# A decoder layer on eight cores: squares moved to ScalarE, one weight unit's low part made earlier, and three small TensorE steps placed at later quarters

## The chip, the cores and the metric

The kernel runs on the eight cores of one Trainium2 chip, all with one program. Each core has TensorE (matrix products into PSUM banks), VectorE, ScalarE, GpSimd and the queue of SyncE, which issues the transfers from memory. The metric is the device time of the slowest core, in microseconds (us). The kernel before took 430.28 us in the median of three runs.

## The reference

One layer of a hybrid decoder on 512 tokens of 1024 channels: RMS norm, a large input projection, three token mixers side by side (gated delta rule, short convolution, forgetting attention), sigmoid gates, an output projection, a convolutional gated MLP, and a last RMS norm. Cut to what the change touches:

```
def rmsnorm(x, g):
    xf = x.astype(jnp.float32)
    y = xf * lax.rsqrt(jnp.mean(xf * xf, axis=-1, keepdims=True) + EPS)
    return (y * g.astype(jnp.float32)).astype(x.dtype)

proj = xn @ w_in
qkv_a, z_a, beta_logit, a_logit, bch, qkv_c, f_logit, gate_logits = split_cols(proj)
qkv_a = jax.nn.silu(causal_dwconv(qkv_a, conv_qkv))
beta = jax.nn.sigmoid(beta_logit)
g = -jnp.exp(a_log) * jax.nn.softplus(a_logit + dt_bias)
```

`beta_logit`, `a_logit` and `f_logit` are twelve columns of the projection in all, here called the narrow products.

## The kernel before, in words

**Tiling.** Each core works on a window of 512 tokens that ends with its own 64, and computes the keys and values of the whole window. The input `x_in` lies channel-major: eight blocks of 128 channels by 512 tokens. The norm is applied late. The matrix products run on `x * gain`, and the row of 1 / rms (`rms_row`) is multiplied in when a product is read out of its bank.

**Split operands.** A float32 product is made of three products of float32r parts: high x high, low x high and high x low (lines 475 to 477). For the input, ScalarE writes the high part `xg_h` (L944) and VectorE the low part `xg_l` (L1338). For the weights, a *piece* of 128 output columns comes in two halves of 128x512; ScalarE casts each half to `w_h` (L937, called `hi`), and VectorE subtracts to get `w_l` (L1308 for the first half, `lo_first`; L1315 for the second, `lo_second`). There are two places for pieces, used in turn, so the high part of piece p waits until TensorE has used piece p - 2.

**The first eight units.** `unit(a, p, ...)` multiplies one piece with all tokens: 24 matmuls, in four quarters of six; `gaps(q)` may put a small step ahead of quarter q. Units 0 to 7 are the four key heads and the four value heads. Units 0 and 1 go to the banks `gb`, the later ones to the two banks `acc`. Small steps between their quarters (function `early_gap`):

- `norm_sums` (L542): column sums of the squares, 16 tiny matmuls, after `xsum_ok` of VectorE.
- `norm_row` (L548): spreads the diagonal of 1 / rms to a row, after `diag_ok` of VectorE.
- `narrow_columns` (L561, L562): the twelve narrow columns, 16 matmuls 512 wide.
- `narrow_turn` (L569): turns them to token-major, after ScalarE's copy `nar_ok`.
- `square_sums` (L554): sums of squares of a key head.

**The squares.** Of the eight blocks of `x_in`, GpSimd squares the first four (L1196, two instructions of two blocks) and adds two and two (L1199); ScalarE squares the last four (L950). VectorE adds ScalarE's (L1344), then both sums (L1346), which gives `xsum_ok`.

**VectorE's loop over the units** (its order is that of the program text): `scaled(u)` reads the bank times `rms_row` (L1366); `lo_first(u+2)`; `silu(u-1)` (L1380); `lo_second(u+2)`; `taps(u)`, three steps of the convolution (L1358) after ScalarE's first tap (L984). After unit 2 it does `softplus_a` (from L1389) on the narrow products, after unit 3 a chain of 18 small steps, after unit 5 the norms of the keys, which GpSimd turns into row operands for TensorE (L618).

**ScalarE's loop**: the second half of a piece's high part, the first tap, the squares of a key head (L976), the first half of the next piece, then the tanh (L998). The copy of the narrow products (L1001) stands behind the tanh of unit 0 and waits for `narrow_columns`.

**Warm-up.** While the first transfers are under way TensorE multiplies zeros (L608): `WARM` matmuls of float32, each of which the trace shows as two instructions.

**Transfers.** SyncE fetches the weights in halves of 1 MB into a ring. A buffer is fetched again when both parts of its pieces are made. The fetch of the masks waits for `norm_sums`.

Of the kernel before, what the change touches and what calls it, by code (L numbers as in the profile page):

```python
# [20 lines left out]
ALU = mybir.AluOpType  # L21
# [29 lines left out]
WARM = 4  # L51
# [80 lines left out]
for _n, _w in (("g1", KT), ("g2", KT), ("conv_qkv", 3 * H * 4), ("conv_sc", H * 3), ("conv_ffn", KF * 2 * 3),  # L132
# [11 lines left out]
    "xsq_pool": "GpSimd: squares, twice, the first half's added, high part of the narrow weights", "xsq_act": "squares by ScalarE",  # L144
# [47 lines left out]
def build(nc, xT, xres_d, consts, masks_d, amask_d, params, w_small, gf_d, wstream, out):  # L192
    ctx = ExitStack()
    with ctx:
# [24 lines left out]
        ws = sb("ws", [P, KT, NARROW])  # L219
# [253 lines left out]
        def _(pe):  # L473
# [113 lines left out]
            def early_gap(u):  # L587
                def gap(q):
                    if u == 1 and q == 2:
                        norm_sums()  # L590
                    if u == 2 and q == 0:
                        norm_row()
                    if u == 2 and q == 2:
                        narrow_columns()
                    if u == 3 and q == 2:
                        narrow_turn()
# [332 lines left out]
        def _(act):  # L929
# [17 lines left out]
            for hf in range(2):  # L947
                hi(1, hf)
            for k in (4, 6):
                act.activation(x_sq[:, k:k + 2, :], x_in[:, k:k + 2, :], ACT.Square).then_inc(sig["xsq_act"], 1)  # L950
# [27 lines left out]
            for u in range(2 * H):  # L978
# [20 lines left out]
                if u == 0:  # L999
# [186 lines left out]
        def _(pool):  # L1186
# [7 lines left out]
            for c in (0, 1):  # L1194
                pool.wait_ge(xin[c], 16)
                pool.tensor_tensor(x_sq[:, 2 * c:2 * c + 2, :], x_in[:, 2 * c:2 * c + 2, :], x_in[:, 2 * c:2 * c + 2, :],  # L1196
                                   ALU.mult).then_inc(sig["xsq_pool"], 1)
            pool.wait_ge(sig["xsq_pool"], 2)
            pool.tensor_tensor(x_sq[:, 0:2, :], x_sq[:, 0:2, :], x_sq[:, 2:4, :], ALU.add).then_inc(sig["xsq_pool"], 1)  # L1199
            pool.wait_ge(sig["ws_in"], 16)  # L1200
            high = ws2[:, :, 0:NARROW]
            pool.tensor_copy(high, ws[:, :, :]).then_inc(sig["xsq_pool"], 1)
            pool.wait_ge(sig["xsq_pool"], 4)
# [92 lines left out]
        def _(dve):  # L1296
# [21 lines left out]
            def lo(p):  # L1318
                lo_first(p)
                lo_second(p)  # L1320
# [22 lines left out]
            dve.wait_ge(sig["xsq_act"], 2)  # L1343
            link(dve.tensor_tensor(x_sq[:, 4:6, :], x_sq[:, 4:6, :], x_sq[:, 6:8, :], ALU.add))  # L1344
            dve.wait_ge(sig["xsq_pool"], 3)
            dve.tensor_tensor(x_sq[:, 0:2, :], x_sq[:, 0:2, :], x_sq[:, 4:6, :], ALU.add).then_inc(sig["xsum_ok"], 1)  # L1346
            dve.wait_ge(sig["rstat_mm"], 1)
# [131 lines left out]
            for u in range(2 * H):  # L1479
                scaled(u)  # L1480
                lo_first(u + 2)
# [5 lines left out]
                lo_second(u + 2)  # L1487
# [393 lines left out]
```

## Time and profile before

| what | us |
|---|---|
| median of 3 runs | 430.28 (430.17 to 446.89) |
| profiled execution | 429.38 |
| its span on the slowest core | 427.6 |
| busy TensorE / VectorE / ScalarE / GpSimd | 396.5 / 287.0 / 179.8 / 135.0 |

A profiled execution comes from the hardware; its own time is 1.8 us over its span, which is the time around the first and last instruction. The spans of the eight cores lie between 424.4 and 427.6 us. A group row gives the number of instructions, busy time, mean length, and the idle time just ahead of them with what ended it. In a timeline row the first number is the start, the second the length, and the brackets hold the idle time ahead of the instruction and who ended it. TensorE's rows are modelled, so a busy TensorE is not one at its peak: at either level of its clock the distance between starts is what a matmul costs.

### The profile page before, as it was taken

The page shows a single profiled execution, that of the slowest core. Times are in us where ns is not written, and L with a number is a line of the kernel's source. Part 1 is how long each engine was busy: PE and PEld are TensorE (multiplying, and loading weights), DVE is VectorE, ACT ScalarE, POOL GpSimd, SP SyncE. Part 2 cuts the span into 40 slices and gives each one's busy share as a digit, 9 for nine tenths or more (in the row PEclk, how much of TensorE's full clock was granted, in tenths as well). Part 3 has the DMA queues.
Part 4 walks back from the last instruction along what each step waited for, and adds up shares of the span by engine and source line. Part 5 has one row for each costly group of instructions (what it writes and reads, how often), then busy time and mean ns, then how long its engine had stood idle before and what let it go on. Part 6 is the DMA issues. An engine that isn't in the chain of part 4 may idle for free.

```text
span 427.6 us, 6219 instructions; the slowest of 8 cores (424.4 to 427.6 us)
## 1 busy us (share of the span) xinstructions
PE 396.5 (93%) x2254; PEld 322.2 (75%) x2254; DVE 287.0 (67%) x620; ACT 179.8 (42%) x368; POOL 135.0 (32%) x122
## 2 busy tenths in 40 slices
PE   5889999689999999899989799999989999999992
PEld 2666888568888888678868588854569999999860
DVE  2955999995457755857849667365662635389995
ACT  3612544332352437666756367612520000035661
POOL 2410012245743265759966468500000000000000
PEclk9598999999999999999989699999999999999997
DMA  7998222022071205874558455599878888898600
GB/s 203 287 338 292 99 100 98 0 100 98 2 246 51 98 2 197 264 241 182 202 170 273 156 188 193 206 297 329 292 267 310 287 294 295 294 287 303 240 0 25
DMA packets 13095, 83.41 MB, mean 195 GB/s; under 512 B 1542, under 2 KB 1798, under 8 KB 3594
## 3 DMA queue, kind: packets, MB, share of 16 engines
q1 hardware_dynamic: 13066, 83.02, 57.5%
q8 instruction: 18, 0.29, 0.3%
q14 instruction: 11, 0.09, 0.1%
HBM read 82.76 MB, written 0.26 MB: 194 GB/s over the span
## 4 chain that ended last, share of the span: by engine, by line
PE 68%; DVE 18%; POOL 6%; issue 3%; ACT 2%; DMA 2%; SPq 0%; DVEq 0%; ACTq 0%; POOLq 0%
PE acc L901 18%; PE acc L529 5%; PE acc L505 4%; PE acc L506 4%; PE acc L507 4%; PE acc L475 4%; PE acc L477 4%; PE acc L476 4%; DVE w_l L1308 3%; POOL w_l L1190 3%; PE gb L921 3%; PE gb L922 2%; DVE cy L1358 2%; PE gb L675 2%; DMA x_in<-xT_in 2%
## 5 line engine op out<-in xcount | busy, mean ns | idle before, releaser
L937 ACT CAST w_h<-ring 128x512 fp32r<-128x512 f32 x148 | 89.1, 620 | 84.6 <-PE acc L507 39.4
L1190 POOL TENSOR_TENSOR w_l<-ring,w_h 128x512 fp32r<-128x512 f32 x52 | 73.5, 1417 | 51.0 <-ACT w_h L937 50.6
L1308 DVE TENSOR_TENSOR w_l<-ring,w_h 128x512 fp32r<-128x512 f32 x66 | 59.5, 906 | 33.8 <-ACT w_h L937 33.5
L901 PE MATMUL acc<-r,ring 128*128 128x128 f32 x576 | 65.5, 275 | 0.0
L901 PEld LDWEIGHTS acc<-r,ring 128*128 128x128 f32 x576 | 64.9, 192 | 0.0
L505 PE MATMUL acc<-w_h,xw_h 128*128 128x512 f32 x96 | 44.7, 465 | 6.9 <-DVE w_l L1308 4.6
L475 PE MATMUL acc<-xg_h,w_h 128*128 128x512 f32 x112 | 47.2, 421 | 2.1 <-DVE w_l L1308 2.1
L477 PE MATMUL acc<-xg_h,w_l 128*128 128x512 f32 x112 | 44.5, 397 | 0.0
L476 PE MATMUL acc<-xg_l,w_h 128*128 128x512 f32 x112 | 44.4, 396 | 0.0
L506 PE MATMUL acc<-w_l,xw_h 128*128 128x512 f32 x96 | 39.2, 408 | 0.0
L507 PE MATMUL acc<-w_h,xw_l 128*128 128x512 f32 x96 | 39.1, 407 | 0.0
L1264 POOL TENSOR_TENSOR olev<-lt,msk 128x256 f32<-128x256 f32 x24 | 21.1, 881 | 27.3 <-DVE lt L1469 19.8
L505 PEld LDWEIGHTS acc<-w_h,xw_h 128*128 128x128 f32 x96 | 19.0, 198 | 12.6 <-DVE w_l L1308 5.1
L1171 ACT ACTIVATE yth<-yc 128x128 f32<-128x128 f32 x11 | 3.4, 312 | 58.6 <-DVE yc L1732 58.6
L475 PEld LDWEIGHTS acc<-xg_h,w_h 128*128 128x128 f32 x112 | 21.4, 191 | 6.5 <-DVE w_l L1308 2.9
L477 PEld LDWEIGHTS acc<-xg_h,w_l 128*128 128x128 f32 x112 | 21.3, 191 | 4.9
L476 PEld LDWEIGHTS acc<-xg_l,w_h 128*128 128x128 f32 x112 | 21.4, 191 | 3.4
L1723 DVE TENSOR_TENSOR u_sb<-acc,rf_row 128x264 f32<-128x264 f32 x11 | 4.7, 430 | 27.0 <-PE acc L901 18.7
L507 PEld LDWEIGHTS acc<-w_h,xw_l 128*128 128x128 f32 x96 | 18.7, 195 | 4.7
L506 PEld LDWEIGHTS acc<-w_l,xw_h 128*128 128x128 f32 x96 | 18.9, 197 | 3.3 <-issue 1.0
L1358 DVE SCALAR_TENSOR_TENSOR cy<-yq,prm,cy 128x511 f32<-128x511 f32 (+2 forms) x24 | 19.0, 791 | 0.6
L675 PEld LDWEIGHTS gb<-xi,olev 128*128 128x128 f32 x96 | 14.8, 196 | 3.5 <-issue 1.5
(323 smaller groups left out, 745.1 us busy)
## 6 DMA issues: line engine op xcount, KB each, us to landing
ring<-wstream_in SPq DMA_DIRECT2D x65, 1024.0 KB, 5.5
rows_ring<-wstream_in SPq DMA_DIRECT2D x5, 1024.0 KB, 6.3
xw_ring<-wstream_in SPq DMA_DIRECT2D x4, 1024.0 KB, 6.3
x_in<-xT_in SPq DMA_DIRECT2D x4, 512.0 KB, 9.2
ring<-wstream_in SPq DMA_DIRECT2D x2, 512.0 KB, 9.7
msk<-masks_in SPq DMA_DIRECT2D x1, 832.0 KB, 16.6
xres<-xres_in SPq DMA_DIRECT2D x1, 264.0 KB
gf<-gf_in SPq DMA_DIRECT2D x1, 264.0 KB
```

The costliest lines, as they stand in the source:

```text
L475: pe.matmul(o, wh, xh, start=start, stop=False)
L476: pe.matmul(o, wh, xl, start=False, stop=False)
L477: return pe.matmul(o, wl, xh, start=False, stop=stop)
L505: pe.matmul(o, xh[:, k, :], h, start=k == 0, stop=False)
L506: pe.matmul(o, xh[:, k, :], l, start=False, stop=False)
L507: pe.matmul(o, xl[:, k, :], h, start=False, stop=k == KT - 1).then_inc(sig["w_used"], 1)
L675: mm = pe.matmul(gb[0][:, P * i:P * i + P], olev[lev % 2][:, i, :], interleaved(xi, lev, i), start=True, stop=True)
L901: mm = pe.matmul(acc[a % 2][:, c:c + P], w[:, at_w:at_w + P], r32[:, k * ROWS:k * ROWS + P], start=k == 0, stop=k == KT - 1)
L937: act.copy(high_of(p, hf), piece_raw(p, hf)).then_inc(sig["hi_ok"], 1)
L1190: pool.tensor_tensor(low_of(p, 1), piece_raw(p, 1), high_of(p, 1).bitcast(F32), ALU.subtract)\
L1308: dve.tensor_tensor(low_of(p, 0), piece_raw(p, 0), high_of(p, 0).bitcast(F32), ALU.subtract)\
L1358: return dve.scalar_tensor_tensor(out=y[:, back:n], in0=x[:, 0:n - back], scalar=tap, in1=y[:, back:n], op0=ALU.mult, op1=ALU.add)
```

## The change

The diff does five things.

1. `WARM` goes from 4 to 7.
2. ScalarE makes all squares, in four instructions of two blocks; those of the first four blocks come ahead of the high part of piece 1. GpSimd makes none and adds none. VectorE makes the first four blocks' addition, so it has three additions in place of two.
3. `lo(2)`, both low halves of unit 2's piece, moves on VectorE from the loop (behind `scaled(0)`) to the place ahead of the wait for `rstat_mm`, the column sums.
4. `norm_sums` goes from quarter 2 to quarter 3 of unit 1, `norm_row` from quarter 0 to quarter 2 of unit 2, `narrow_columns` from quarter 2 of unit 2 to quarter 0 of unit 3, `narrow_turn` from quarter 2 of unit 3 to quarter 0 of unit 4.
5. ScalarE's copy of the narrow products goes from behind the tanh of unit 0 to behind that of unit 1.

```
@@ early_gap
-                    if u == 1 and q == 2:
+                    if u == 1 and q == 3:
                         norm_sums()
-                    if u == 2 and q == 0:
+                    if u == 2 and q == 2:
                         norm_row()
-                    if u == 2 and q == 2:
+                    if u == 3 and q == 0:
                         narrow_columns()
-                    if u == 3 and q == 2:
+                    if u == 4 and q == 0:
                         narrow_turn()
@@ ScalarE
-            for hf in range(2):
-                hi(1, hf)
-            for k in (4, 6):
+            for k in (0, 2, 4, 6):
+                if k == 4:
+                    for hf in range(2):
+                        hi(1, hf)
                 act.activation(x_sq[:, k:k + 2, :], x_in[:, k:k + 2, :], ACT.Square).then_inc(sig["xsq_act"], 1)
...
-                if u == 0:
+                if u == 1:
                     act.wait_ge(sig["nar_mm"], 1)
@@ GpSimd
-            for c in (0, 1):
-                pool.wait_ge(xin[c], 16)
-                pool.tensor_tensor(x_sq[:, 2 * c:2 * c + 2, :], x_in[:, 2 * c:2 * c + 2, :], x_in[:, 2 * c:2 * c + 2, :],
-                                   ALU.mult).then_inc(sig["xsq_pool"], 1)
-            pool.wait_ge(sig["xsq_pool"], 2)
-            pool.tensor_tensor(x_sq[:, 0:2, :], x_sq[:, 0:2, :], x_sq[:, 2:4, :], ALU.add).then_inc(sig["xsq_pool"], 1)
@@ VectorE
             dve.wait_ge(sig["xsq_act"], 2)
+            dve.tensor_tensor(x_sq[:, 0:2, :], x_sq[:, 0:2, :], x_sq[:, 2:4, :], ALU.add)
+            dve.wait_ge(sig["xsq_act"], 4)
             link(dve.tensor_tensor(x_sq[:, 4:6, :], x_sq[:, 4:6, :], x_sq[:, 6:8, :], ALU.add))
-            dve.wait_ge(sig["xsq_pool"], 3)
             dve.tensor_tensor(x_sq[:, 0:2, :], x_sq[:, 0:2, :], x_sq[:, 4:6, :], ALU.add).then_inc(sig["xsum_ok"], 1)
+            lo(2)
             dve.wait_ge(sig["rstat_mm"], 1)
...
                 scaled(u)
-                lo_first(u + 2)
+                if u:
+                    lo_first(u + 2)
```

VectorE, from the addition of all squares to unit 1's read-out, before (`w_l0<-ring1` is the low part of unit 2's piece):

```order
L1346 TENSOR_TENSOR x_sq<-x_sq 128x1024 [waits xsq_pool,v_chain]
L1348 TENSOR_SCALAR col<-fb0 128x4 [waits rstat_mm]
...
L1354 COPY rms_row<-fb1 128x512 [waits rown_mm]
L1366 TENSOR_TENSOR yq0<-gb0,rms_row 128x512 [waits w_used,v_chain]
L1308 TENSOR_TENSOR w_l0<-ring1,w_h0 128x512 [waits hi_ok]
L1315 TENSOR_TENSOR w_l0<-ring1,w_h0 128x512 [waits hi_ok]
L1358 SCALAR_TENSOR_TENSOR cy0<-yq0,prm,cy0 128x511 [waits qy_tap]
```

The same place now:

```order
L1342 TENSOR_TENSOR x_sq<-x_sq 128x1024 [waits v_chain]
L1303 TENSOR_TENSOR w_l0<-ring1,w_h0 128x512 [waits hi_ok]
L1310 TENSOR_TENSOR w_l0<-ring1,w_h0 128x512 [waits hi_ok]
L1345 TENSOR_SCALAR col<-fb0 128x4 [waits rstat_mm]
...
L1351 COPY rms_row<-fb1 128x512 [waits rown_mm]
L1363 TENSOR_TENSOR yq0<-gb0,rms_row 128x512 [waits w_used,v_chain]
L1355 SCALAR_TENSOR_TENSOR cy0<-yq0,prm,cy0 128x511 [waits qy_tap]
```

The two subtractions that unit 2 needs now stand ahead of the wait for the column sums.

ScalarE, from the first tap of unit 0 to that of unit 1, before (`w_h1<-ring1` is the second half of unit 3's piece):

```order
L984 ACTIVATE cy0<-yq0,prm 128x512 [waits acc_free0]
L998 ACTIVATE yq0<-cy0 128x512 [waits qy_ok]
L1001 COPY nar<-fb2 24x512 [waits nar_mm]
L937 CAST w_h1<-ring1 128x512 [waits w_used,ring_in1]
L984 ACTIVATE cy1<-yq1,prm 128x512 [waits acc_free1]
```

And now, up to the copy:

```order
L985 ACTIVATE cy0<-yq0,prm 128x512 [waits acc_free0]
L999 ACTIVATE yq0<-cy0 128x512 [waits qy_ok]
L937 CAST w_h1<-ring1 128x512 [waits w_used,ring_in1]
L985 ACTIVATE cy1<-yq1,prm 128x512 [waits acc_free1]
L977 ACTIVATE sq<-kv 128x512 [waits q_done]
L937 CAST w_h0<-ring2 128x512 [waits w_used,ring_in2]
L999 ACTIVATE yq1<-cy1 128x512 [waits qy_ok]
L1002 COPY nar<-fb2 24x512 [waits nar_mm]
```

Four instructions that feed units 1, 3 and 4 no longer stand behind the wait for the narrow products.

## Rows read from the trace of the kernel before

**Rows 1.** The page: its head, and TensorE's clock in 40 slices.
```profile
span 427.6 us, 6219 instructions; the slowest of 8 cores (424.4 to 427.6 us)
...
PEclk9598999999999999999989699999999999999997
```
**Rows 2.** Waits, 0 to 75 us: engine, line, releaser, total, times, longest (us).
```profile
DVE w_l L1315 <- ACT w_h L937: 5.2, 2, 4.9
...
ACT nar L1001 <- PE fb L562: 4.9, 1, 4.9
```
**Rows 3.** Timeline of VectorE, 11 to 52 us.
```profile
11.20 4.77 DVE L1338 SCALAR_TENSOR_TENSOR xg_l<-x_in,prm,xg_h 128x512 fp32r<-128x512 f32 x2 [0.32 <-ACT xg_h L944]
...
21.60 1.23 DVE L1346 TENSOR_TENSOR x_sq<-x_sq 128x1024 f32<-128x1024 f32 x1
...
26.07 0.16 DVE L1348 TENSOR_SCALAR col<-fb 128x4 f32<-128x4 f32 x1 [3.25 <-PE fb L542]
...
31.29 0.69 DVE L1366 TENSOR_TENSOR yq<-gb,rms_row 128x512 f32<-128x512 f32 x1
...
33.10 2.32 DVE L1358 SCALAR_TENSOR_TENSOR cy<-yq,prm,cy 128x511 f32<-128x511 f32 x3
35.33 0.69 DVE L1366 TENSOR_TENSOR yq<-gb,rms_row 128x512 f32<-128x512 f32 x1
...
42.10 0.69 DVE L1315 TENSOR_TENSOR w_l<-ring,w_h 128x512 fp32r<-128x512 f32 x1 [4.89 <-ACT w_h L937]
...
49.61 0.20 DVE L1389 TENSOR_TENSOR lg<-fb,col 128x48 f32<-128x48 f32 x1
...
51.29 0.69 DVE L1366 TENSOR_TENSOR yq<-acc,rms_row 128x512 f32<-128x512 f32 x1 [0.76 <-PE acc L477]
```
**Rows 4.** Timeline of ScalarE, 12 to 43 us.
```profile
12.76 2.56 ACT L944 ACTIVATE xg_h<-x_in,prm 128x512 fp32r<-128x512 f32 x4 [0.47 <-DMA x_in<-xT_in]
...
16.81 1.14 ACT L937 CAST w_h<-ring 128x512 fp32r<-128x512 f32 x2 [1.49 <-DMA ring<-wstream_in]
17.86 2.00 ACT L950 ACTIVATE x_sq<-x_in 128x1024 f32<-128x1024 f32 x2
...
32.01 0.72 ACT L984 ACTIVATE cy<-yq,prm 128x512 f32<-128x512 f32 x1 [6.95 <-DVE yq L1366]
...
40.98 0.58 ACT L1001 COPY nar<-fb 24x512 f32<-24x512 f32 x1 [4.89 <-PE fb L562]
```
**Rows 5.** Timeline of TensorE, 1 to 48 us.
```profile
1.32 6.25 PE L608 MATMUL fb<-nar 128*128 128x512 f32 x8 [1.32 <-POOL nar L1193]
...
24.20 1.84 PE L542 MATMUL fb<-cst,x_sq 128*128 128x1 f32 x16
...
29.40 1.12 PE L548 MATMUL fb<-diag,cst 128*128 128x512 f32 x2 [0.53 <-DVE diag L1351]
...
32.63 0.50 PE L475 MATMUL acc<-xg_h,w_h 128*128 128x512 f32 x1 [2.11 <-DVE w_l L1308]
...
47.23 1.06 PE L569 MATMUL fb<-cst,nar 24*128 24x12 f32 x8
```
**Rows 6.** Timeline of GpSimd: the addition of the first four blocks' squares.
```profile
12.71 2.71 POOL L1199 TENSOR_TENSOR x_sq<-x_sq 128x1024 f32<-128x1024 f32 x1
```
**Rows 7.** The input's low part, L1338: shortest, median and longest ns, first and last start.
```profile
L1338 DVE SCALAR_TENSOR_TENSOR xg_l<-x_in,prm,xg_h x8: 740/741/2870, 7.9 to 18.5; 128x512 fp32r<-128x512 f32 x8
```
**Rows 8.** The chain that ended last: two of units 0 and 1's matmuls (start, us).
```profile
19.43 0.43 PE gb L476
...
22.54 0.23 PE gb L476
```
**Rows 9.** Busy time by stretch; behind POOL's: granted clock, DMA share, GB/s.
```profile
32.00:36.00 4.00, 3.37 (x10) 2.68 (x11) 3.93 (x7) 1.28 (x2) 0.00 (x0) 0.72 1.04 332
```
**Rows 10.** L645 (key products, chunks 0 to 3), of core 2 and then core 3.
```profile
L645 PE MATMUL gb<-kb,kv x32: 270/275/377, 85.5 to 230.3; 128*128 128x128 f32 x32
...
L645 PE MATMUL gb<-kb,kv x32: 270/275/377, 83.9 to 228.6; 128*128 128x128 f32 x32
```

More of the change, by code:

```diff
@@ L50 @@
 KD = 4
-WARM = 4
+WARM = 7
 RING = 7
@@ L143 @@
     "warm_ok": "zeros to warm up on", "v_chain": "VectorE's own: links of chains of small steps",
-    "xsq_pool": "GpSimd: squares, twice, the first half's added, high part of the narrow weights", "xsq_act": "squares by ScalarE",
+    "wsh_ok": "high part of the narrow weights", "xsq_act": "squares by ScalarE",
     "xsum_ok": "all squares added to two tiles",
@@ L1193, in _ @@
             pool.memset(nar[:, :], 0.0).then_inc(sig["warm_ok"], 1)
-            for c in (0, 1):
-                pool.wait_ge(xin[c], 16)
-                pool.tensor_tensor(x_sq[:, 2 * c:2 * c + 2, :], x_in[:, 2 * c:2 * c + 2, :], x_in[:, 2 * c:2 * c + 2, :],
-                                   ALU.mult).then_inc(sig["xsq_pool"], 1)
-            pool.wait_ge(sig["xsq_pool"], 2)
-            pool.tensor_tensor(x_sq[:, 0:2, :], x_sq[:, 0:2, :], x_sq[:, 2:4, :], ALU.add).then_inc(sig["xsq_pool"], 1)
             pool.wait_ge(sig["ws_in"], 16)
             high = ws2[:, :, 0:NARROW]
-            pool.tensor_copy(high, ws[:, :, :]).then_inc(sig["xsq_pool"], 1)
-            pool.wait_ge(sig["xsq_pool"], 4)
+            pool.tensor_copy(high, ws[:, :, :]).then_inc(sig["wsh_ok"], 1)
+            pool.wait_ge(sig["wsh_ok"], 1)
             pool.tensor_tensor(ws2[:, :, NARROW:], ws[:, :, :], high.bitcast(F32), ALU.subtract).then_inc(sig["ws2_ok"], 1)
@@ L1486, in _ @@
                     silu(u - 1)
-                lo_second(u + 2)
+                if u:
+                    lo_second(u + 2)
                 if u == 2 * H - 1:
```

## The prediction

> **What bounds the kernel now.** I read the page first, then the waits of the first 75 us, then the timelines of the engines there. The head of the page gives a span of 427.6 us on the slowest core, core 2, which all rows below are of where nothing else is said; the clock line shows a half-rate slice early on, a part of one after 32 us, and some behind 210 us [rows 1]. The change only touches the first 50 us. There the longest wait that VectorE has in its loop is 4.9 us for a high half from ScalarE, and ScalarE's own is 4.9 us for the narrow products [rows 2]. The timelines show that it is one stall: ScalarE's tanh of unit 0 is done, the copy of the narrow products stands next and waits until 40.98, and only behind it is the high half cast that VectorE's L1315 needs at 42.10 [rows 3, 4]. TensorE reaches the narrow products late because unit 2 cannot start before 32.63: its low part is made on VectorE behind the first read-out, which waits for the norm row [rows 3, 5]. So the path is squares, sums, norm row, read-out, low part of unit 2, narrow products, copy, high half, VectorE's loop. Behind 42 us VectorE runs with one idle time of 0.76 us up to unit 3's read-out at 51.29 [rows 3]; VectorE carries the path from there to the first chunk.
>
> **Does a gain at 50 us reach the end?** Core 3 starts the first chunk's key products 1.6 us ahead of core 2 (83.9 to 85.5) and the last chunk's 1.7 us ahead (228.6 to 230.3) [rows 10]. The 144.8 us between are the same on both, so work and transfers behind the first chunk follow it one to one, and I carry the gain through at its full size.
>
> **The change, part by part**, on core 2. Distances between matmuls are 0.23 us at the upper level of the clock and 0.43 at the lower [rows 8].
>
> *Squares off GpSimd.* The input's low part takes 740 ns where it is alone and up to 2870 ns; the two at 11.20 take 4.77 us, and GpSimd's additions and squares lie in that time [rows 3, 6, 7]. With GpSimd idle I take 740 each, though the trace shows no run without GpSimd at that place: the bounds are 740 and what stands there now. ScalarE ends the high parts at 12.76 + 2.56 = 15.32 [rows 4], so the last low part ends at about 16.1, not 19.2, and unit 0 at 16.1 + 3 x 0.23 = 16.8 if the clock is at its upper level [rows 8]. By the Trainium skill's page GPSIMD Engine Reference, Specifications, GpSimd shares its SBUF interfaces with VectorE; the trace agrees, with the 2870 against 740 ns.
>
> *Squares on ScalarE.* Two more instructions of 1.0 us each (two take 2.00) [rows 4] run at 15.35 to 17.35, of which 1.49 us were idle, waiting for the weights at 16.81. The two casts of piece 1 follow at 17.35 to 18.4, half a microsecond late, and the last two squares end at 20.4. VectorE's low halves of piece 1 come at 17.95 to 19.15, an us earlier than now because the input's low part is done. Then three additions of 1.25 (1.23 in its row; the second waits for 20.4): 20.4 + 2 x 1.25 = 22.95. Now the sum is ready at 21.60 + 1.23 = 22.83 [rows 3]. So the sums themselves gain nothing; the extra squares cost 0.1 us.
>
> *Quarter 3 for the column sums.* Unit 1 starts at 18.65 and has 18 matmuls ahead of them, 18 x 0.23 = 4.1: 22.8, just when the sum is ready. They run 22.95 to 24.85 by their 1.84 us; now they end at 26.04 [rows 5]. Six matmuls more, 1.4 us, end unit 1 at 26.3.
>
> *Low part of unit 2 early, norm row at quarter 2.* VectorE makes the two halves at 22.95 to 24.2, inside its wait for the sums, at no cost. So unit 2 starts at 26.3, with no stall where 2.11 us stand now. Twelve matmuls, 2.75 us, put the norm row at 29.05. Its diagonal needs 29.40 - 26.07 = 3.33 us from the sums [rows 3, 5], so it is ready at 28.2: TensorE no longer waits for it, it waits for TensorE, 0.85 us. From the norm row to the read-out of unit 0 it is 31.29 - 29.40 = 1.9: 30.95 against 31.29. Behind the read-out stood two low halves that covered ScalarE's first tap (from 31.29 to 33.10 three instructions, 0.6 apart). They are gone; the tap is bare: 0.72 + 0.03 for the start, then 2.23 for the three taps [rows 3, 4]. Unit 1's read-out starts at 30.95 + 0.72 + 0.75 + 2.23 = 34.65 against 35.33. **Term one: -0.7.**
>
> *Narrow products at unit 3.* The norm row takes 1.12, so TensorE ends unit 2 at 30.2 + 2.75 = 32.95. Unit 3 could not start then: its first low half comes behind unit 1's read-out, at 35.9. The 16 narrow matmuls, 16 x 0.23 = 3.7 us, fill just that hole and end at 36.65. The copy stands behind tanh 1, so ScalarE casts the second half of piece 3 at 35.4 and VectorE's L1315 finds it made. **Term two: -4.9**, the whole of that wait [rows 3]. What is late next is unit 3's first small step, the square sums of key head 0: silu at 35.85 to 36.5, square to 37.2. TensorE waits 0.5 us, sums for 0.95 (half of the 1.84 for half as many), and runs unit 3's 24 matmuls from 38.15 to 43.65.
>
> *Narrow turn at unit 4.* It runs at 43.65 to 44.7 by its 1.06 [rows 5]. VectorE arrives at softplus after two rounds of 4 x 0.6 + 2.23 at 43.95 and waits 0.8 us for it. Now it comes at 49.61 without that wait, but waits 0.76 behind it for unit 3 [rows 3]. Unit 3 is done long before, so the one takes the place of the other: **term three: 0.0**, and with softplus' 0.9 (51.29 - 0.76 - 49.61) unit 3's read-out starts at 45.65 where now it is 51.29. The sum is **-5.6**.
>
> *Warm-up.* Eight instructions take 6.25 us and end at 7.57 [rows 5]; then TensorE is idle until unit 0, and a matmul of unit 0 still costs 0.43 at 19.43, against 0.23 at 22.54 [rows 8]. Six more instructions reach about 10 us at 0.43 each, where unit 0 starts, and 12.7 at the mean of 0.78 of the eight, which would still be hidden, as unit 0's end hangs on the low parts. Alone it gives little, since unit 0 follows the input's low parts; but at 0.43 unit 0 would end past 20.3 and the sums come 1.5 us later. The clock granted behind holes is what the trace leaves open. It was 0.72 in 32 to 36, behind the stall that ends at 32.63 [rows 5, 9]. In the new order a hole of 1.8 us stays between unit 0 (16.8) and unit 1 (18.65). If the clock falls in unit 1 for as long as it did in that stretch, eight matmuls cost 0.2 more, less 0.2 that the wait for the sum hides: -4.2 in place of -5.6. Eight cores have eight chances for it and the slowest counts, so I take the middle, **-5**. The Trainium skill, TensorE: Matmul & The Clock Gate, What's actually happening, says that the throttled clock is the default and activity releases it. By that rule the holes that go are worth something of their own; the hole after unit 0 speaks for the smaller gain.
>
> **How it stands to the time.** The profiled execution took 429.38 us, 1.8 over its span, and the median run 430.28, 0.9 over it. 429.38 - 5.0 = 424.4, and 0.9 for the median: **425.2 us** forecast, with its own range of 423.8 to 427.2 (the small end for one fallen clock and a start that moves less).
>
> **Rivals.**
>
> *The clock stays low through units 1 and 2* (slower than before). Up to the norm row 36 matmuls stand on the path, unit 1's 24 and half of unit 2. At 0.43 each costs 0.2 more: 7.2 us. The read-outs then move by +7.2 - 5.6 = +1.6: 431.9. It decides from 28 slow matmuls on. For it: unit 0's matmul at 19.43 ran so before, and the new order puts all norm steps behind more matmuls than the old. Against it: the clock was back at 22.54 with unit 1 under way, and the new order has fewer holes than the old. Chance 0.07.
>
> *The gain is taken back later* by something that the first 90 us don't show: the weight stream, which a faster start asks for earlier while the first transfers still run at 332 GB/s and a DMA share of 1.04 [rows 9], or GpSimd's row operands. Half of it gone gives 428. Core 3 against core 2 speaks against it, though by 1.6 us only and not by 5. Chance 0.12.
>
> *The input's low part stays slow*, because transfers into the same memory slow it and not GpSimd. Then unit 1 starts an us later than I have it and VectorE's added 1.25 us of addition lie on the path: sums ready at 24.1, which costs 1.2: 426.4 to 427. Against it: the median of the eight is 741 ns [rows 7] while the transfers run all through. Chance 0.05.
>
> *More than the sum*: the half-rate slices behind 210 us [rows 1] fall otherwise when the stalls there are met 5 us earlier. Every 8 matmuls that get the upper level give 1.6 us: 421 to 423. Chance 0.08.
>
> The forecast has the other 0.68. The range of 422.3 to 429.3 takes in the forecast's, the lost-half case and part of the last, and leaves out the slow end and the far end of the gains, not over 2 in 10. Two per cent, 8.6 us, is about what a measurement of this kernel tells from no change. Faster by that would be under 421.7: 0.05. Slower, above 438.9: 0.02. Within: 0.93.
>
> **What would show it.** In the profile after: L1333 (the input's low part) at 740 ns throughout; unit 0 over at about 17; column sums ending near 24.9; unit 2 without a stall near 26.3; narrow products at 33 to 36.7; no wait of VectorE for a high half at 36 to 42; unit 3's read-out at 45.7; L645 first at 79.9 to 81.3. A granted clock under 1 at 20 to 24 marks the smaller gain. It is wrong if ScalarE, now with 2 us more ahead of piece 1, delays unit 1 on a core whose weights land early, if a wait for the copy of the narrow products shows at unit 4, or if L645 is early and the end is not.

## The result, and the profile after

| | before | after |
|---|---|---|
| median of 8 executions | 430.02 us | 425.19 us |
| ratio, with 95% interval | | 0.9888 [0.987, 0.9907] |
| the profiled execution's own time | 429.38 us | 425.27 us |
| its spans, core by core | 424.4 to 427.6 us | 417.8 to 423.4 us |
| its mean span over the 8 cores | 426.4 us | 421.55 us |

The change takes 4.8 us off, where 5 were forecast (425.2 us). The comparisons leave executions out in which one die is disturbed. The page of the profile after is of core 0, now the slowest; its head and clock line are:

```profile
span 423.4 us, 6230 instructions; the slowest of 8 cores (417.8 to 423.4 us)
...
PEclk9999899999999999999999699999999999999997
```

Against [rows 1] the half-rate slice early on is gone: slice five, at 42 to 53 us, has 8 tenths. To read the steps one by one I compare core 2 with core 2. First its VectorE timeline after (start in us, duration of one or of the group, engine, line, operation, output<-input, shapes, and in brackets the idle time ahead and what ended it), which answers to [rows 3]:

```profile
21.67 1.30 DVE L1342 TENSOR_TENSOR x_sq<-x_sq 128x1024 f32<-128x1024 f32 x1
...
25.06 0.16 DVE L1345 TENSOR_SCALAR col<-fb 128x4 f32<-128x4 f32 x1 [0.90 <-PE fb L542]
...
30.88 0.69 DVE L1363 TENSOR_TENSOR yq<-gb,rms_row 128x512 f32<-128x512 f32 x1
32.36 2.32 DVE L1355 SCALAR_TENSOR_TENSOR cy<-yq,prm,cy 128x511 f32<-128x511 f32 x3 [0.79 <-ACT cy L985]
34.60 0.68 DVE L1363 TENSOR_TENSOR yq<-gb,rms_row 128x512 f32<-128x512 f32 x1
...
36.40 0.69 DVE L1310 TENSOR_TENSOR w_l<-ring,w_h 128x512 fp32r<-128x512 f32 x1
...
39.23 0.69 DVE L1363 TENSOR_TENSOR yq<-acc,rms_row 128x512 f32<-128x512 f32 x1
...
44.87 0.21 DVE L1386 TENSOR_TENSOR lg<-fb,col 128x48 f32<-128x48 f32 x1 [0.91 <-PE fb L569]
...
45.70 0.68 DVE L1363 TENSOR_TENSOR yq<-acc,rms_row 128x512 f32<-128x512 f32 x1
```

The four L1363 are the read-outs of units 0 to 3. The second low half of unit 3's piece (L1310, 36.40) has no bracket: it and what follows run without the wait of 4.9 us for ScalarE's high half that stood in [rows 2, 3]. What is left is 0.79 for the bare first tap and 0.91 for the narrow turn, both forecast.

Not all of those 4.9 us were the order of the steps. In the kernel before, five cores (0, 2, 5, 6 and 7) have a clock of 0.50 for 3.4 us near 33 us, behind the stall ahead of unit 2, and wait 4.9 us. The three others have none there and wait 3.3, as core 3:

```profile
40.55 0.69 DVE L1315 TENSOR_TENSOR w_l<-ring,w_h 128x512 fp32r<-128x512 f32 x1 [3.29 <-ACT w_h L937]
```

So 1.6 of the 4.9 us go with this fall of the clock.

The TensorE timeline of the same core, which answers to [rows 5]:

```profile
18.72 0.49 PE L475 MATMUL gb<-xg_h,w_h 128*128 128x512 f32 x1 [1.08 <-DVE w_l L1303]
...
23.11 1.92 PE L542 MATMUL fb<-cst,x_sq 128*128 128x1 f32 x16
...
29.09 1.02 PE L548 MATMUL fb<-diag,cst 128*128 128x512 f32 x2
...
37.20 1.05 PE L554 MATMUL fb<-cst,sq 128*128 128x1 f32 x8 [0.64 <-ACT sq L977]
...
43.77 1.06 PE L569 MATMUL fb<-cst,nar 24*128 24x12 f32 x8
44.76 1.05 PE L554 MATMUL fb<-cst,sq 128*128 128x1 f32 x8
```

Unit 1 starts at 18.72 and unit 2 has no row of a stall: its first matmul comes at 26.36, behind unit 1's last. The norm row is at 29.09, the narrow products fill the hole ahead of unit 3, and behind unit 1's start a wait of 0.64 for the square is all that is left, where 2.11 us stood ahead of unit 2.

| core 2, start in us | before | forecast | after |
|---|---|---|---|
| read-out, unit 0 | 31.29 | 30.95 | 30.88 |
| read-out, unit 1 | 35.33 | 34.65 | 34.60 |
| read-out, unit 3 | 51.29 | 45.65 | 45.70 |
| L645, first chunk | 85.5 | 79.9 to 81.3 | 79.7 |
| L645, last chunk | 230.3 | | 225.9 |
| span | 427.6 | | 422.1 |

The two starts of L645 come from this group of instructions by line, of core 2 (shortest, median and longest ns, then first and last start), to hold against [rows 10]:

```profile
L645 PE MATMUL gb<-kb,kv x32: 270/275/377, 79.7 to 225.9; 128*128 128x128 f32 x32
```

Over the eight cores the means move in the same way: unit 3's read-out from 50.62 to 45.15, the first chunk from 84.78 to 79.79, the column sums' start from 24.14 to 22.56. That splits the 5.0 us at the first chunk in three. The column sums start 1.6 us earlier. The way from them to the first chunk takes 59.6 us before and 56.5 after on cores where the clock does not fall on it, 3.1 less. The rest, 0.3, is the clock: before, a fall makes this way 1.6 us longer on five cores, and after, one elsewhere makes it up to 1.2 longer on five. From the first chunk to the end the mean is 341.6 us before and 341.8 after, so nothing is gained or lost there.

**What was not forecast** is where the clock falls. Before, all eight cores had a stretch at the lower level in the first 45 us. After, none has. Instead five cores (0, 3, 4, 6 and 7) fall to 0.50 for 3.4 us near 46 us. The stretches of core 0 and, in the last row, core 2 (columns: us, busy time and count of TensorE, its weight loads, VectorE, ScalarE, GpSimd; granted clock, DMA share, GB/s):

```profile
44.00:48.00 4.00, 4.00 (x24) 3.49 (x23) 3.00 (x10) 1.86 (x3) 0.00 (x0) 0.85 0.12 47
48.00:52.00 4.00, 4.00 (x14) 3.12 (x14) 2.85 (x5) 1.85 (x6) 0.00 (x0) 0.72 0.60 178
```

```profile
48.00:52.00 4.00, 4.00 (x23) 3.42 (x22) 3.72 (x11) 2.51 (x7) 0.00 (x0) 1.00 0.48 129
```

Core 0 gets 14 matmuls done where core 2 gets 23. TensorE is busy 4.00 of 4.00 us in each row, so its busy time does not tell this slowdown; the count beside it and the clock do. Downstream, VectorE on core 0 then waits for the small exponentials behind unit 3's taps, and on core 2 it does not (0.73 to 1.08 us on the five cores):

```profile
51.90 0.18 DVE L1396 TENSOR_SCALAR bet<-bet 128x16 f32<-128x16 f32 x1 [1.08 <-ACT spu L963]
```

The way from the column sums to the first chunk shows the price on a core: 57.3 to 57.7 us on the five, 56.5 or 56.6 on the other three.

### The profile page after: what moved, and what is told of

Read it like the earlier page. It is cut to its first block, busy times and chain, and to the rows that moved or that the text cites. A ratio compares the mean times of both kernels' runs of the same rounds, so it can differ in the third digit from the quotient of the medians.

```text
span 423.4 us, 6230 instructions; the slowest of 8 cores (417.8 to 423.4 us)
## 1 busy us (share of the span) xinstructions
PE 394.6 (93%) x2260; PEld 319.5 (75%) x2260; DVE 285.8 (68%) x621; ACT 181.0 (43%) x370; POOL 128.6 (30%) x119
## 4 chain that ended last, share of the span: by engine, by line
PE 66%; DVE 18%; POOL 6%; ACT 3%; DMA 3%; issue 3%; SPq 1%; DVEq 0%; ACTq 0%; POOLq 0%
PE acc L901 19%; PE acc L529 5%; PE acc L505 4%; DVE w_l L1303 4%; PE acc L506 4%; PE acc L507 4%; PE acc L475 4%; PE acc L476 3%; PE acc L477 3%; DVE cy L1355 3%; POOL w_l L1191 3%; DMA x_in<-xT_in 3%; PE gb L921 3%; PE gb L922 2%; PE gb L675 2%
## 5 line engine op out<-in xcount | busy, mean ns | idle before, releaser
L1303 DVE TENSOR_TENSOR w_l<-ring,w_h 128x512 fp32r<-128x512 f32 x66 | 61.1, 931 | 35.9 <-ACT w_h L937 35.6
L505 PEld LDWEIGHTS acc<-w_h,xw_h 128*128 128x128 f32 x96 | 18.7, 195 | 14.2 <-DVE w_l L1303 7.1
L476 PEld LDWEIGHTS acc<-xg_l,w_h 128*128 128x128 f32 x112 | 21.6, 193 | 3.7 <-issue 0.2
L1722 DVE TENSOR_TENSOR u_sb<-acc,rf_row 128x264 f32<-128x264 f32 x11 | 4.7, 430 | 27.0 <-PE acc L901 18.7
```

The source lines that it names most:

```text
L476: pe.matmul(o, wh, xl, start=False, stop=False)
L505: pe.matmul(o, xh[:, k, :], h, start=k == 0, stop=False)
L1303: dve.tensor_tensor(low_of(p, 0), piece_raw(p, 0), high_of(p, 0).bitcast(F32), ALU.subtract)\
```

## The experiments

The theory is the forecast's path: squares, sums, low part of unit 2, narrow products, copy, high half, VectorE. The rivals are a clock that pays or takes back part of it, and a gain that one part of the change makes alone. Medians near each other are told apart by the mean span over the eight cores, averaged over the same executions as the ratio; ± is its standard error. The last column is of the profiled execution, the range over its cores.

| kernel | median us, all executions | ratio to before | mean core span | first L645 behind the column sums |
|---|---|---|---|---|
| before | 430.02 | | 425.26 to 425.66 | 59.6 to 61.3 |
| after, both times | 425.19, 424.10 | 0.9888, 0.9874 | 420.86 ± 0.15 | 56.5 to 57.7 |
| four warm-up matmul groups | 424.74 | 0.9892 [0.9879, 0.9905] | 420.71 ± 0.26 | 56.5 to 57.7 |
| squares back on GpSimd | 427.65 | 0.9952 [0.9935, 0.9969] | 423.31 ± 0.23 | 56.4 to 57.6 |
| low part of unit 2 in the loop, norm row at quarter 0 | 430.57 | 1.0013 [0.9999, 1.0027] | 425.88 ± 0.21 | 62.2 to 63.8 |
| copy behind tanh 0 | 428.06 | 0.9948 [0.9931, 0.9965] | 423.71 ± 0.22 | 59.4 to 61.4 |
| before, narrow steps moved | 430.11 | 1.0022 [1.0009, 1.0034] | 426.42 ± 0.17 | 60.0 to 62.6 |
| before, squares moved | 428.96 | 0.9988 [0.9971, 1.0004] | 424.75 ± 0.16 | 59.7 to 62.2 |
| after, narrow turn at quarter 3, both times | 423.79, 424.44 | 0.9868, 0.9875 | 419.99 ± 0.41, 420.73 ± 0.12; together 420.36 ± 0.24 | 56.1 to 56.3 |
| after, square sums at quarter 2 | 424.88 | 0.9892 [0.9873, 0.9911] | 420.42 ± 0.34 | 56.5 to 56.6 |
| after, exponentials first | 425.81 | 0.9902 [0.9877, 0.9927] | 420.74 ± 0.20 | 56.5 to 56.6 |
| after, both low parts early | 424.15 | 0.9875 [0.9851, 0.9898] | 419.94 ± 0.25 | 55.2 to 56.9 |

### The warm-up

```diff
-WARM = 7
+WARM = 4
```

> The changed kernel with WARM back at 4. Theory: three warm-up matmuls fewer leave TensorE idle from 7.6 to about 10.8 us, its granted clock falls to 0.50 before or in unit 0 as in the kernel before, unit 0 ends past 20 us where it now ends at 17.9, the column sums (L542) start near 24.7 in place of 21.1 to 23.5, and all behind moves by 1.0 to 1.5 us: 426.2 to 426.7. Rival: unit 0 hangs on the input's low parts and not on the clock, so the warm-up is worth nothing here: 425.2, column sums where they are now.

The time is that of after. The clock does fall: on six of eight cores for 3.4 us from 9.4 to 12 us on, under unit 0. Core 4's stretches with four groups, then core 4 of the kernel before:

```profile
10.00:14.00 4.00, 3.49 (x8) 2.79 (x9) 3.29 (x6) 3.58 (x6) 0.00 (x0) 0.57 1.04 286
14.00:18.00 4.00, 3.83 (x18) 2.83 (x16) 2.60 (x5) 4.00 (x7) 0.00 (x0) 1.00 0.99 312
```

```profile
14.00:18.00 4.00, 2.87 (x7) 1.61 (x6) 4.00 (x5) 2.08 (x4) 1.53 (x1) 0.50 0.99 270
```

In the first, the clock is back at 1.00 while unit 0 still hangs on its low parts, and the column sums start at 21.6 to 22.6, where after's mean is 22.56. So the longer warm-up does keep that fall away, and it is worth nothing measurable; my price of 1.5 us for it falls, and the rival of this run stands. Before, the low clock lasted longer, 10.2 us on four cores from 9.4 to 12 us on, and reached into unit 1. Whether GpSimd's work had to do with that, the next run asks.

### Squares back on GpSimd

```diff
 (GpSimd)
+for c in (0, 1):
+    pool.tensor_tensor(x_sq[..2c:2c+2..], x_in, x_in, ALU.mult)
+pool.tensor_tensor(x_sq[:, 0:2, :], x_sq[:, 0:2, :], x_sq[:, 2:4, :], ALU.add)
 (ScalarE)
-for k in (0, 2, 4, 6): (hi(1, hf) ahead of k == 4)
+for hf in range(2): hi(1, hf)
+for k in (4, 6):
 (VectorE: two additions, not three)
```

> The changed kernel with the first four blocks' squares and their addition back on GpSimd, and two additions on VectorE in place of three. Theory: the input's low part (L1333 in the changed kernel) takes up to 2.9 us again while GpSimd works, 740 ns behind it; its last one ends near 19.2 in place of 16.7; unit 1 starts near 20 and the column sums near 24, about 1 us later than now: 426.0 to 426.4. Rival A: transfers slow the low part, then it shows long instructions in both kernels, which the changed kernel's 744 to 752 ns already speak against. Rival B: the sums wait for the additions, not for unit 1, and since the addition that VectorE saves gives 1.25 us back, nothing is lost: 425.2.

Undoing this part costs 2.4 us in mean span, half of the whole gain, where about 1 us was expected here and the forecast had the sums gain nothing by it. The input's low part (duration shortest, median, longest, ns) with GpSimd at work on core 5, and below it core 0 of after:

```profile
L1339 DVE SCALAR_TENSOR_TENSOR xg_l<-x_in,prm,xg_h x8: 737/740/2853, 7.8 to 18.7; 128x512 fp32r<-128x512 f32 x8
```

```profile
L1333 DVE SCALAR_TENSOR_TENSOR xg_l<-x_in,prm,xg_h x8: 744/746/752, 8.1 to 16.0; 128x512 fp32r<-128x512 f32 x8
```

The transfers keep the same share of the DMA engines in both (0.99 to 1.03 in each stretch of 4 us from 8 to 20 us, core 0), and the long instructions stand only beside GpSimd's, so it is GpSimd that stretches VectorE's instruction. The Trainium skill, GPSIMD Engine Reference, Specifications, has the two engines share their SBUF interfaces; the trace agrees, with 2853 against 752 ns as the longest. The last low part starts at 18.7 in place of 16.0, unit 0 ends late, and the clock falls at 14 to 16 us on seven of eight cores, for 3.4 us on five of them and 6.8 on two. The column sums start at 25.26 in the mean, 2.7 later, and the way from them to the first chunk is that of after. VectorE's wait for them, core 5 (longest wait last):

```profile
DVE col L1350 <- PE fb L543: 4.2, 1, 4.2
```

The column sums stand behind 18 matmuls of unit 1 in this order, and behind 12 in the kernel before, so unit 1's late and slow start reaches them here with six matmuls more behind it. How the 2.7 us divide between late low parts and the slow clock behind them is not separated.

### The low part of unit 2 in the loop, norm row at quarter 0 of unit 2

```diff
-            lo(2)
-    if u:
-        lo_first(u + 2)          (and lo_second)
+    lo_first(u + 2)
 ...
-                    if u == 2 and q == 2:
+                    if u == 2 and q == 0:
```

> The changed kernel with unit 2's low part back behind the first read-out, and the norm row back at quarter 0 of unit 2 (at quarter 2 it would wait for itself). Theory: TensorE stalls again between units 1 and 2, which starts near 31.9 in place of 26.7; the narrow products start near 37.5, the narrow turn near 48.8, and VectorE waits 4.5 us at softplus in place of 0.9: 428 to 429. Rival: VectorE's loop has slack there, the two halves cost only their 1.2 us: 426.4.

Expected 428 to 429 us, with 3.6 more of waiting at softplus; measured +5.0 in mean span. With these two steps undone, which have to go together, the whole change is worth nothing. TensorE, VectorE and a stretch of core 2:

```profile
31.91 0.80 PE L475 MATMUL acc<-xg_h,w_h 128*128 128x512 f32 x1 [2.11 <-DVE w_l L1303]
...
45.36 0.69 DVE L1310 TENSOR_TENSOR w_l<-ring,w_h 128x512 fp32r<-128x512 f32 x1 [2.92 <-ACT w_h L937]
...
51.56 0.21 DVE L1385 TENSOR_TENSOR lg<-fb,col 128x48 f32<-128x48 f32 x1 [3.25 <-PE fb L569]
...
32.00:36.00 4.00, 4.00 (x10) 3.13 (x11) 3.93 (x7) 1.29 (x4) 0.00 (x0) 0.50 0.99 345
```

The stall of 2.11 ahead of unit 2 is back to the hundredth, with one of 1.88 ahead of the norm row (1.86 to 1.88 on all cores; 0.53 in [rows 5]). The second comes from the norm row's place, so the run does not price the low part by itself. The wait at softplus is 3.25 us where 4.5 was expected, and in its stead the wait for the high half is back with 2.92, because the copy behind tanh 1 now waits for the narrow products. At 27.6 to 31.1 us the clock falls to 0.50 on all eight cores, and the time follows how long it stays there. Unit 3's read-out stands 27.6 to 27.7 us behind the column sums on the two cores with 3.4 us of it, 28.3 to 29.0 on the five with 6.8 and 29.9 on the one with 10.2, against 22.6 in after. That the 1.4 us over the expectation are this clock fits these numbers; no run has these stalls without it. The Trainium skill, TensorE: Matmul & The Clock Gate, What's actually happening, says that activity releases the throttle; the trace agrees in its direction, since unit 2's matmuls run at 1.00 in after, where nothing halts ahead of them.

### The copy behind tanh 0

```diff
-                if u == 1:
+                if u == 0:
```

> The changed kernel with ScalarE's copy of the narrow products back behind the tanh of unit 0 (the narrow products themselves stay at unit 3). Theory: the second half of piece 3 is cast 1.9 us later, the square of key head 0 too, so TensorE starts unit 3 1.8 us later and VectorE gets to softplus as much later: 426.5 to 427. This splits the 4.9 us of the stall: if this comes to under 2 us, most of it was that the narrow products came late, not that the copy stood in front. Rival: the copy's place is the whole of it: 430.

Expected +1.8, measured +2.8. ScalarE, TensorE and a stretch, of core 3:

```profile
36.01 0.57 ACT L1002 COPY nar<-fb 24x512 f32<-24x512 f32 x1 [1.25 <-PE fb L562]
...
38.30 1.05 PE L554 MATMUL fb<-cst,sq 128*128 128x1 f32 x8 [2.33 <-ACT sq L977]
...
40.00:44.00 4.00, 4.00 (x13) 3.12 (x13) 3.93 (x8) 2.49 (x5) 0.00 (x0) 0.66 0.82 296
```

ScalarE waits 1.25 us for the products, its next casts and squares are late by that, and TensorE stands still for 2.33 us ahead of unit 3. The hole is the same on all cores. Behind it the clock falls at 38 to 40 us on seven of eight cores, and once more at 48 to 50 on four of them. The wait was expected; the fall is what the sum left out. On core 7, where the clock stays up there, unit 3's read-out stands 24.3 us behind the column sums, 1.7 more than the 22.6 in after, and that is the sum; on the seven others it stands 25.9 to 27.5 behind. The copy's place behind tanh 1 is thus needed for the gain.

### The kernel before with the narrow steps moved alone

```diff
-                    if u == 2 and q == 2:
+                    if u == 3 and q == 0:          (narrow products)
-                    if u == 3 and q == 2:
+                    if u == 4 and q == 0:          (narrow turn)
-                if u == 0:
+                if u == 1:                         (copy)
```

> The kernel before with only the narrow products at quarter 0 of unit 3, their turn at quarter 0 of unit 4 and ScalarE's copy behind the tanh of unit 1. Theory: VectorE's wait of 4.9 us for the high half goes, but unit 2 still starts near 32.6 us, so units 2, the narrow products and unit 3 in a row put the narrow turn near 50 to 51 and VectorE waits 6 us for it at softplus: nothing is gained, 429.5 to 431. Rival: the narrow products' place is the whole stall by itself: 425.

No gain: 1.2 us slower in mean span than before. VectorE of core 3:

```profile
45.62 0.69 DVE L1315 TENSOR_TENSOR w_l<-ring,w_h 128x512 fp32r<-128x512 f32 x1 [2.73 <-ACT w_h L937]
...
51.81 0.21 DVE L1389 TENSOR_TENSOR lg<-fb,col 128x48 f32<-128x48 f32 x1 [3.25 <-PE fb L569]
```

The wait for the high half was expected to go and only gets smaller (2.73; 1.4 on the two cores whose clock does not fall at 32 to 34 us), since the copy still waits for the products. Of the 6 us expected at softplus 3.25 come. Unit 2 still stalls for 2.11 us on every core. Moving the small steps out of the way has not helped while unit 2 itself stalls.

### The kernel before with the squares moved alone

```diff
 (ScalarE)
+for k in (0, 2, 4, 6): (hi(1, hf) ahead of k == 4)
 (GpSimd)
-squares and addition
 (VectorE)
+dve.tensor_tensor(x_sq[:, 0:2, :], x_sq[:, 0:2, :], x_sq[:, 2:4, :], ALU.add)
```

> The kernel before with only the squares moved: ScalarE makes all, GpSimd none, VectorE adds one time more; four warm-up matmuls, all else as before. Theory: the input's low part takes 740 ns throughout and unit 0 is no longer held up, as the undoing of it in the changed kernel cost 2.4 us: column sums 1 to 2.4 us earlier, all behind follows, 427.3 to 428.8. Rival: with the column sums at quarter 2 TensorE comes to them ahead of the additions, which end at 22.9 as before, so only about 1 us is gained: 428.7.

0.9 us faster in mean span, the rival's size. TensorE of core 2:

```profile
22.51 1.92 PE L542 MATMUL fb<-cst,x_sq 128*128 128x1 f32 x16 [1.28 <-DVE x_sq L1342]
...
31.84 0.73 PE L475 MATMUL acc<-xg_h,w_h 128*128 128x512 f32 x1 [2.11 <-DVE w_l L1303]
```

The column sums start 1.8 us earlier (22.4 in the mean, against 24.14). TensorE now reaches them 1.3 us before the sum is ready (1.27 to 1.36 on the eight cores), as the rival has it. Behind this hole the clock falls at 24 to 26 us on seven of eight cores, and on five of them again at 31 to 33, behind unit 2's stall, which is still there. The way from the column sums to the first chunk is 61.4 us in the mean, against 60.6 before, so 0.8 of the 1.8 us are lost on it. It goes with the falls: 59.7 us on the one core without one there, 60.5 on the two with one, 62.0 to 62.2 on the five with two. The squares are worth 0.9 us alone and 2.4 as the last part. The difference has these two pieces: at the column sums they give 1.8 and not 2.7, and behind them the clock takes 0.8 back.

### Why the clock falls near 46 us: turn and square sums apart

After has the narrow turn (eight matmuls of 12 columns) and the square sums of key head 1 (eight of one column) in a row for 2.1 us at the start of unit 4, without a hole. Two edits separate them:

```diff
-                    if u == 4 and q == 0:
+                    if u == 3 and q == 3:          (narrow turn)
```

> The changed kernel with the narrow turn at quarter 3 of unit 3 in place of quarter 0 of unit 4. Theory: ScalarE's copy is done at 40.9 us and quarter 3 starts near 42.8, so TensorE doesn't wait; VectorE's wait of 0.9 us at softplus goes. The turn then no longer stands right ahead of the square sums of unit 4, both of which are tiny matmuls in which TensorE does little; if it is this run of them that lets the granted clock fall near 46 us on five of eight cores, the clock stays at 1.00 there and VectorE's wait of 0.7 to 1.1 us for the small exponentials goes too: 0.9 to 1.8 us less, 423.4 to 424.3. Rival: the clock falls for the hole ahead of unit 3 (0.6 us), then the low stretch stays and only 0.9 is gained: 424.3.

> The version with the narrow turn at quarter 3 of unit 3 once more, since its first time stood on four executions. If the wait of 0.9 us at softplus and the low stretch near 46 us are on the path, the mean core span is again near 420.0, under the changed kernel's 420.8 to 420.9, and no core shows a low clock between 40 and 55 us. If the first result was chance, the mean is 420.8 or more.

```diff
-    if 3 <= u < H + 3 and q == (2 if u == H + 2 else 0):
+    if 3 <= u < H + 3 and q == (2 if u in (4, H + 2) else 0):
```

> The changed kernel with the square sums of key head 1 at quarter 2 of unit 4 in place of quarter 0, behind which they stood right after the narrow turn. Theory: nothing waits for them early, so this changes only what TensorE does in one go: the low stretch near 46 us goes or gets rare, with it the wait for the small exponentials: 0.7 to 1.1 us less on the cores that had it, 424.2 to 425. Rival: the low stretch has another cause and stays: 425.2, low at 45 to 50 on about half of the cores.

Either edit removes the fall: no core of 16 with the turn earlier, and none of 8 with the sums later, has a low stretch at 40 to 55 us. In the kernel after it is five of eight, and three of eight in the second run of it. Core 3, which falls in after, with the turn earlier:

```profile
48.00:52.00 4.00, 4.00 (x23) 3.45 (x23) 3.43 (x14) 2.25 (x6) 0.00 (x0) 1.00 0.70 256
```

So it is these two steps in a row that the fall needs here; the hole of 0.64 us ahead of unit 3 stands in all of these kernels. What the fall is worth shows on the way from the column sums to the first chunk. With the sums later it is 56.5 or 56.6 us on all eight cores, as on the cores of after that do not fall, against 57.3 to 57.7 on those that do: 0.8 to 1.2 us on such a core. With the turn earlier it is 56.1 to 56.3 on all 16 cores, so of the 0.9 us at softplus 0.3 come through; unit 3's read-out then waits 0.3 us for TensorE.

In the whole time little of this is seen. With the turn earlier the first four executions gave a mean span of 419.99 ± 0.41, near the 420.0 of the theory, and the repeat 420.73 ± 0.12, which is nearer to what was named for chance (420.8 or more). Together they give 420.36 ± 0.24, and the sums later 420.42 ± 0.34, against 420.86 ± 0.15 of after (11 executions): half a microsecond, within the noise of both.

The repeat of after, for a reference:

> The changed kernel once more, beside the two others on one chip, for the mean core span and for how often the clock falls near 46 us. Every theory expects 425.2 and a mean core span of 420.9 (before: 425.3 to 425.5).

It gives 424.10 us with 0.9874 [0.9855, 0.9893], the same gain within the noise, and a mean span of 420.80 ± 0.10.

### The small exponentials ahead of the cast

```diff
+                if u == 3: (small exponentials)
                 if 0 < u < 2 * H - 1:
                     hi(u + 3, 0)
```

> The changed kernel with ScalarE's three small exponentials ahead of the first half of piece 6 in place of behind it. Theory: VectorE's wait of 0.7 to 1.1 us behind unit 3 comes from ScalarE's wait for TensorE's unit 4, which the low stretch near 46 us lengthens; with the exponentials ahead of that cast the low stretch stays but costs VectorE nothing: 424.2 to 424.7. Rival: TensorE itself carries the path there; then the wait shows up at unit 4's read-out and nothing is gained: 425.2.

In the whole time no gain shows: 420.74 ± 0.20 against 420.86 ± 0.15. Two of eight cores, 1 and 7, still fall at 45 to 48 us. But on both the wait is gone and the first chunk starts 56.5 and 56.6 us behind the column sums, as where nothing falls. Core 1, whose clock is low from 48.1 to 51.5 us:

```profile
51.76 0.17 DVE L1396 TENSOR_SCALAR bet<-bet 128x16 f32<-128x16 f32 x1
```

So the theory holds up to the first chunk: the fall reaches VectorE only through ScalarE's order, and it costs nothing there once that is changed. In the mean of eight cores that would be 0.4 to 0.7 us, by the three and five fallen cores in the two traces of after; 0.1 ± 0.25 was measured, so whether it reaches the end stays open.

### One step further

The narrow turn earlier, and piece 3's high and low parts made ahead of the loop in VectorE's wait for the norm row (1.73 us on core 2 of after), with head 0's square sums at quarter 1:

```diff
+            hi(3, 1)                       (ScalarE, ahead of its loop)
+            lo(3)                          (VectorE, ahead of the wait for the norm row)
-                if u:
+                if u > 1:                  (ScalarE hi, VectorE lo_first, lo_second)
-... q == (2 if u == H + 2 else 0):
+... q == (2 if u == H + 2 else 1 if u == 3 else 0):
-                    if u == 4 and q == 0:
+                    if u == 3 and q == 3:
```

> The version with the narrow turn at quarter 3 of unit 3, and besides: both halves of unit 3's piece cast on ScalarE ahead of its loop and their low parts made on VectorE in its wait of 1.7 us for the norm row; the square sums of key head 0 at quarter 1 of unit 3. Theory: TensorE runs from unit 2 to unit 3 without its hole of 0.6 us, VectorE has two halves less in its loop; both get to unit 3's read-out 0.5 to 1.0 us earlier than that version: mean core span 419.0 to 419.5, time about 423. Rival: the turn and the square sums now stand close enough again that the clock falls there: low stretch at 38 to 50 us and no gain.

The norm row's wait and unit 3's read-out, core 0:

```profile
28.54 0.69 DVE L1353 COPY rms_row<-fb 128x512 f32<-128x512 f32 x1 [0.56 <-PE fb L548]
...
42.54 0.69 DVE L1365 TENSOR_TENSOR yq<-acc,rms_row 128x512 f32<-128x512 f32 x1 [0.29 <-PE acc L477]
```

The wait is filled (0.56 is left of it) and the first chunk starts 55.2 or 55.3 us behind the column sums on seven of eight cores, one less than with the turn alone; on core 1, whose clock falls at 27 us, it is 56.9. No core falls at 38 to 50 us, against the rival. At the end 419.94 ± 0.25 in mean span is 0.9 ± 0.3 under after, and short of the 419.0 to 419.5 expected. Against the turn alone the 0.4 us are within the noise. It has the lowest mean span of the versions, and its median, 424.15, is not told apart from after's.

## Why the prediction came out as it did

**Unit 0 and the squares.** The low part takes 739 to 754 ns on all cores, 740 forecast. Unit 0 ends later than forecast on core 2: TensorE's idle time ahead of unit 1 began at 17.64, not at 16.8. Unit 1 starts at 18.72 (forecast 18.65), the column sums at 23.11 (22.95), the norm row at 29.09 (29.05). The price of the squares was a step that failed. The text says "the sums themselves gain nothing" and allows 1.2 us in a rival; undoing them costs 2.4 us. I compared when the sum of squares is ready, 22.83 and 22.95, and this holds (22.97 measured). What I left out of their price is that the new order puts the column sums behind six more matmuls of unit 1, so that unit 1's start, late and at a low clock with GpSimd at work, decides: the sums start at 24.14 in the mean before, 25.26 with GpSimd's squares in the new order, 22.56 after.

**Term one, -0.7**, read-out of unit 1 at 34.65: 34.60. The bare tap is there with 0.79 where 0.75 was forecast.

**Term two, -4.9**, VectorE's wait for the high half. It is gone whole, and the square of key head 0 is late next by 0.64 where 0.5 was forecast. Two undoings hold it up: the low part and the norm row put back give +5.0, the copy's place +2.8. What I did not see is that 1.6 of the 4.9 on core 2 go with a fall of the clock, since three cores without it wait 3.3: on those the term is that much smaller.

**Term three, 0.0**, softplus in place of the wait for unit 3: 0.91 against 0.8 forecast, with unit 3's read-out at 45.70 against 45.65. The sum of -5.6 on core 2 holds, and as the first chunk's start on core 2 moves by 5.8 and its span by 5.5, the gain goes through to the end.

**The allowance for the clock** was the other step that failed, in its place. It put a fall into unit 1, behind a hole of 1.8 us, and -4.2 for it. The hole was 1.08 us and no core fell there. A fall came at 46 us on five of eight cores instead, behind the narrow turn and the square sums, and costs 0.8 to 1.2 us up to the first chunk on such a core, against the 1.4 that I took. The forecast of -5 is met by 4.8, and that the two are so near is in part luck. On core 2, which has no such fall, the gain is 5.5. The slowest core of the profiled execution is now core 0, which gained only 3.2 (426.6 to 423.4). Its first chunk moves by 3.3 us: its way from the column sums there goes from 61.2 to 57.7, with a fall before and a fall after, and its column sums start at 23.53, 0.3 later than before and the latest of the eight. So the slowest core is one whose column sums start late and whose clock falls as well, and I forecast neither. The spans lie 5.6 us apart (417.8 to 423.4) where it was 3.2 before, and most of that is there at the first chunk already (77.6 to 81.2 us, before 83.9 to 85.6). Why the column sums start between 21.10 and 23.53 on the eight cores was not looked into.

**The warm-up**, 1.5 us if it were missing: no loss was measured without its extension. Its upper bound has a slip: six more instructions at 0.78 reach 12.3 us from 7.57, not 12.7; in after the fourteen end at 10.17. **The rivals** did not come: the clock was not low through units 1 and 2, no half of the gain went in the weight stream (first chunk -5.8, last chunk -4.4 and span -5.5 on core 2), the low part did not stay slow, and the low stretches behind 210 us gave nothing more, as the time from the first chunk to the end stayed.

## What to carry over

Before moving small steps behind a stall, remove the stall: with the low part back in the loop nothing was left of the gain, and the narrow steps moved alone made the kernel 1.2 us slower. What the early low part gives alone, in the kernel before, was not run. Undo each part of a change apart, and also try it alone, because the two prices differ (0.9 us alone, 2.4 as the last). Price a hole or a late operand together with the clock behind it: the two undoings that opened a hole of over 2 us cost 1.0 and 1.4 us more than was expected from the waits. And read a wait on several cores before you price it: the 4.9 us on the slowest core were 3.3 on a core whose clock had not fallen.

## What the runs showed of the chip

A run of small matmuls of 2.1 us without a hole (twelve columns and one column) is followed by a clock of 0.50 for 3.4 us on five, three, three, two and one of eight cores in the kernels that have it and no hole of over 2 us behind 20 us (two runs of after, four warm-up groups, exponentials first, squares back on GpSimd). It is followed by none on eight, sixteen and eight cores where it is split. TensorE counts as busy throughout.

Holes were followed by the same fall. One of 2.33 us was on seven of eight cores, one of 2.11 on five of eight in the kernel before, and one of 1.3 us ahead of the column sums on seven of eight where the squares were moved alone. Holes of 1.88 and 2.11 us close together went with it on all eight. Those of 1.01 to 1.32 us ahead of unit 1 in after were followed by none.

GpSimd's two-operand multiply and add stretch a 128x512 VectorE instruction that reads and writes SBUF from 740 to 2853 ns, and leaving them out is worth 2.4 us at the end of the kernel.
